# The context's states for both directions from one group, and small products of TensorE placed between large ones

## The diff under test

- The reversed context (slot 1) is gone: its array, its group, its edges. Group 0 now carries both directions: gates of two tiles with two sets of weights (four sets of rows), weights and states twice, with the sums over time taken one way and the other.
- The context goes to the second half of the buffer, so slot 2 goes to the first and waits for no product; slot 3 waits for the context's products.
- The key columns and the value columns of `w_in` land under semaphores of their own, keys first.
- The edge products of slots 0, 2, 3 and 4 are formed together ahead of the first group.
- Gate products, the long sums of slots 3 and 4, the own slot's edge and gate products and the products of the later modulation are put one to six at a time behind single large products.

```diff
--- before.py
+++ after.py
+HB = [1, None, 0, 1, 0, 1]
+EI = [0, None, 1, 2, 3]
+GROUPS = [(0, 0)] + [(sl, g) for sl in (2, 3, 4, 5) for g in range(4)]
+NG = 13
...
-BLOCKS = [(0, 0, 1), (1, 0, 1), (2, 0, 1), (2, 1, 1), (2, 2, 1), (2, 3, 1), (3, 0, 4), (4, 0, 4)]
+BLOCKS = [(0, 0, 1), (2, 0, 1), (2, 1, 1), (2, 2, 1), (2, 3, 1), (3, 0, 4), (4, 0, 4)]
...
+R_NT = [4] + B_NT[1:]
+KW0 = [0] + [GT0[n] + 2 for n in range(1, NG + 1)]
...
-M3 = {n: range(5 * (n - 3), min(5 * (n - 2), NM3)) for n in range(3, 13)}
-M3_MM = {(5, 3): 0, (7, 0): 1, (8, 0): 2, (9, 3): 3, (11, 0): 4, (13, 0): 5}
-LOADS = {3: (6, 7), 4: (8, 9), 5: (10, 11), 6: (12, 13), 7: (14, 15), 10: (16, 17)}
+M3 = {n: range(5 * (n - 2), min(5 * (n - 1), NM3)) for n in range(2, 12)}
+M3_MM = {(3, 3): 0, (6, 0): 1, (7, 0): 2, (8, 2): 3, (10, 0): 4, (11, 3): 5}
+LOADS = {2: (5, 6), 3: (7, 8), 4: (9, 10), 5: (11, 12), 6: (13, 14), 9: (15, 16)}
...
-            if n >= 3:
+            if n >= 2:
                 sp.wait_ge(s_mdl, n - 1)
-            sp.dma_start(out=xg[(n - 1) % 2][:, :, 0:W], in_=xs_d[sl][:, g * W:(g + 1) * W].rearrange("(k p) n -> p k n", p=128)).then_inc(s_xg[(n - 1) % 2], 16)
-
-        for n in range(2):
-            sp.dma_start(out=xg[0][:, :, n * CTX:(n + 1) * CTX], in_=xs_d[n].rearrange("(k p) n -> p k n", p=128)).then_inc(s_xc, 16)
+            sp.dma_start(out=xg[n % 2][:, :, 0:W], in_=xs_d[sl][:, g * W:(g + 1) * W].rearrange("(k p) n -> p k n", p=128)).then_inc(s_xg[n % 2], 16)
+
+        sp.dma_start(out=xg[0][:, :, 0:CTX], in_=xs_d[0].rearrange("(k p) n -> p k n", p=128)).then_inc(s_xc, 16)
...
+        def mod3_part(b, at, j):
+
+            if j == 0:
+                pe.wait_ge(s_m3a, 8 * (b + 1))
+            mm = pe.matmul(at[:, j:j + 1], lhsT=m3acc[b % 2][:, j * 128:(j + 1) * 128], rhs=ones[:, 0:1], start=True, stop=True)
+            if j == 3:
+                mm.then_inc(s_m3ps, 1)
+
+        def gate_waits(b):
+
+            pe.wait_ge(s_mdl, B_LAST[b] + 1)
             if b:
                 pe.wait_ge(s_gg, b)
-            if b >= 6:
-                pe.wait_ge(s_m3, 1 if b == 6 else 4)
-            if g0 == 0:
-                for h in range(4):
-                    for k in range(8):
-                        pe.matmul(PB[7][:, h * 8:(h + 1) * 8], lhsT=w_in[:, k, KCOL + h * 128:KCOL + (h + 1) * 128], rhs=hE[:, sl, k, :], start=(k == 0), stop=(k == 7))
-            pe.wait_ge(s_mdl, B_LAST[b] + 1)
-            for i in range(B_NT[b]):
-                c0 = (4 * g0 + i) * 128
-                for k in range(8):
-                    mm = pe.matmul(PB[7][:, 32 + i * 8:40 + i * 8], lhsT=hTs[sl % 2][:, k, c0:c0 + 128], rhs=wgb[:, sl, k, :], start=(k == 0), stop=(k == 7))
-            mm.then_inc(s_eps, 1)
-
-        def own_gates():
...
+        def own_gate_waits():
+
+            pe.wait_ge(s_win, 256)
             pe.wait_ge(s_gg, NB)
             pe.wait_ge(s_m3, NM3 // 8)
-            for hc in range(8):
-                for k in range(8):
-                    pe.matmul(PB[7][:, hc * 8:(hc + 1) * 8], lhsT=w_in[:, k, 1024 + hc * 128:1024 + (hc + 1) * 128], rhs=hE[:, OWN, k, :], start=(k == 0), stop=(k == 7))
             pe.wait_ge(s_mdl, NGO)
-            for i in range(NT):
-                for k in range(8):
+
+        def own_gate_part(part, parts):
+
+            for x in range(192 * part // parts, 192 * (part + 1) // parts):
+                k = x % 8
+                if x < 64:
+                    hc = x // 8
+                    mm = pe.matmul(PB[7][:, hc * 8:(hc + 1) * 8], lhsT=w_in[:, k, 1024 + hc * 128:1024 + (hc + 1) * 128], rhs=hE[:, OWN, k, :], start=(k == 0), stop=(k == 7))
+                else:
+                    i = (x - 64) // 8
                     mm = pe.matmul(PB[7][:, 64 + i * 16:80 + i * 16], lhsT=hTs[1][:, k, i * 128:(i + 1) * 128], rhs=w_in[:, k, 3072:3088], start=(k == 0), stop=(k == 7))
-            mm.then_inc(s_oin, 1)
+                if x == 191:
+                    mm.then_inc(s_oin, 1)
+
+        def long_sum_part(b, j):
...
+            if j == 0:
+                pe.wait_ge(s_gli, b + 1)
+                pe.matmul(PB[7][:, 160:224], lhsT=triL, rhs=g_nf[:, 0:16, :], start=True, stop=False)
+            else:
+                pe.matmul(PB[7][:, 160:160 + (16 - j) * 4], lhsT=ones, rhs=g_nf[:, j:16, :], start=False, stop=(j == 15))
+            if j == 15:
+                pe.matmul(PB[7][:, 224:228], lhsT=ones, rhs=g_tot, start=True, stop=True).then_inc(s_gD, 1)
 
         def slot_sums(b):
...
+        def between(n, h, v, k):
+
+            at = 2 * (4 * n + h) + v
+            b = BLOCK_OF[n]
+            if b and n == B_FIRST[b] and h == 0 and R_NT[b] == 4:
+                gate_part(b, 8 * v + k, 16)
+            for b16 in (5, 6):
+                a0 = 8 * B_FIRST[b16] - 1
+                if a0 <= at < a0 + 3:
+                    gate_part(b16, 8 * (at - a0) + k, 24)
+                s0 = 8 * B_FIRST[b16] + 5
+                if s0 <= at < s0 + 2:
+                    long_sum_part(b16, 8 * (at - s0) + k)
+            if n == NG - 1 and h < 3:
+                own_gate_part(8 * (2 * h + v) + k, 48)
+            if v and (n, h) in M3_MM and k % 2 == 0:
+                mod3_part(M3_MM[n, h], PB[7][:, 240:244], k // 2)
 
         def k_mm(n, h):
             sl, g = GROUPS[n]
@@ -623,72 +678,98 @@
             if e >= 2:
                 pe.wait_ge(s_kta, e - 1)
             for k in range(8):
-                mm = pe.matmul(PB[e % 2][:, 0:W], lhsT=w_in[:, k, KCOL + h * 128:KCOL + (h + 1) * 128], rhs=hTs[sl % 2][:, k, g * W:(g + 1) * W], start=(k == 0), stop=(k == 7))
+                mm = pe.matmul(PB[e % 2][:, 0:W], lhsT=w_in[:, k, KCOL + h * 128:KCOL + (h + 1) * 128], rhs=hTs[HB[sl]][:, k, g * W:(g + 1) * W], start=(k == 0), stop=(k == 7))
+                if k < 7:
+                    between(n, h, 0, k)
             mm.then_inc(s_kps, 1)
+            between(n, h, 0, 7)
 
         def v_mm(n, t):
             sl, g = GROUPS[n]
             q, c0 = GT0[n] + t, (GT[n] * g + t) * 128
+            if q == 0:
+                pe.wait_ge(s_vw, 128)
             if q >= 2:
                 pe.wait_ge(s_vev, q - 1)
             for k in range(8):
-                mm = pe.matmul(PB[2 + q % 2], lhsT=hTs[sl % 2][:, k, c0:c0 + 128], rhs=w_in[:, k, VCOL:VCOL + 512], start=(k == 0), stop=(k == 7))
+                mm = pe.matmul(PB[2 + q % 2], lhsT=hTs[HB[sl]][:, k, c0:c0 + 128], rhs=w_in[:, k, VCOL:VCOL + 512], start=(k == 0), stop=(k == 7))
+                if k < 7:
+                    between(n, t, 1, k)
             mm.then_inc(s_vps, 1)
+            between(n, t, 1, 7)
...
-        slot_gates(0)
-        for n in range(NG):
-            sl = GROUPS[n][0]
+        for j, sl in enumerate((0, 2, 3, 4)):
             for h in range(4):
+                for k in range(8):
+                    mm = pe.matmul(PB[6][:, (4 * j + h) * 8:(4 * j + h + 1) * 8], lhsT=w_in[:, k, KCOL + h * 128:KCOL + (h + 1) * 128], rhs=hE[:, sl, k, :], start=(k == 0), stop=(k == 7))
+        mm.then_inc(s_edge, 1)
+        gate_waits(0)
+        gate_part(0, 0, 1)
+        k_mm(0, 0)
+        max_T(0)
+        k_mm(0, 1)
+        max_spread(0)
+        k_mm(0, 2)
+        slot_sums(0)
+        k_mm(0, 3)
+        v_mm(0, 0)
+        v_mm(0, 1)
+        for n in range(1, NG):
+            b = BLOCK_OF[n]
+            first = n == B_FIRST[b]
+            for h in range(4):
+                if first and h == 0 and R_NT[b] == 4:
+                    gate_waits(b)
+                if n == NG - 1 and h == 0:
+                    own_gate_waits()
                 k_mm(n, h)
-                if n and h == 3:
+                if h == 3:
                     state_mm(n - 1)
-                if h < GT[n]:
-                    v_mm(n, h)
-                if h == 0 and n in B_FIRST:
-                    max_T(BLOCK_OF[n])
+                if first and h == 1:
+                    max_T(b)
+                if first and h == 2:
+                    max_spread(b)
                 if (n, h) in M3_MM:
-                    pe.wait_ge(s_gg, BLOCK_OF[n] + 1)
-                    mod3_mm(M3_MM[n, h], PB[7][:, 240:244])
-                if h == 1 and n in B_FIRST:
-                    max_spread(BLOCK_OF[n])
-                if h == 2 and n in B_FIRST:
-                    slot_sums(BLOCK_OF[n])
+                    pe.wait_ge(s_gg, b + 1)
+                if h == 3 and n + 1 in (B_FIRST[5], B_FIRST[6]):
+                    gate_waits(b + 1)
+                v_mm(n, h)
+                if first and h == 2 and R_NT[b] == 4:
+                    slot_sums(b)
                 if h == 3 and n == NG - 1:
                     pe.wait_ge(s_gm[0], 1)
                     pe.transpose(PB[7][0:8, 384:512], m_part8, ident).then_inc(s_gm[6], 1)
-                if n and h in (1, 2) and 2 * h <= GT[n - 1]:
+                if h in (1, 2) and 2 * h <= GT[n - 1]:
                     k_T(n - 1, h - 1)
-                if h == 3 and n in B_LAST and n < NG - 1:
```

(118 more changed lines are left out.)

127 lines of the change are left out of this document (53 added, 74 removed).

## The computation

```python
def mlstm_branch(pm, conv_w, conv_b, b_i, b_f, state):
    B, L, _ = pm.shape
    qk = jax.nn.silu(dwconv3(pm[..., :2 * MLSTM_W], conv_w, conv_b, axis=1))
    q, k = qk[..., :MLSTM_W], qk[..., MLSTM_W:]
    vm = pm[..., 2 * MLSTM_W:3 * MLSTM_W]
    gates = pm[..., 4 * MLSTM_W:].astype(jnp.float32).reshape(B, L, 2, N_DIR, MLSTM_HEADS)
    log_i = gates[:, :, 0] + b_i
    log_f = jax.nn.log_sigmoid(gates[:, :, 1] + b_f)
    ...
    h, state = mlstm_chunkwise(both_dirs(heads(q)), both_dirs(heads(k)) * (MLSTM_DH ** -0.5),
                               both_dirs(heads(vm)), dir_gates(log_i), dir_gates(log_f), state)
    ...

def mlstm_chunkwise(q, k, v, log_i, log_f, state):        # per chunk of 128 tokens
        ...
        b_last = b[..., -1]
        g = b_last[..., None] - b + li
        m_new = jnp.maximum(b_last + m, g.max(-1))
        w_old = jnp.exp(b_last + m - m_new)
        w_k = jnp.exp(g - m_new[..., None])
        C = w_old[..., None, None] * C + jnp.einsum('bhs,bhsd,bhse->bhde', w_k, kc, vc)
        n = w_old[..., None] * n + jnp.einsum('bhs,bhsd->bhd', w_k, kc)
...
        hc = ctx * (1 + csc1) + csh1
        pc_m = jnp.einsum('bld,dn->bln', hc, w_in[l][:, 2 * GMLP_W:])
        _, _, ctx_state = mlstm_branch(pc_m, *mparams, zero_state(B))
        hx = x * (1 + sc1) + sh1
        px = jnp.einsum('bld,dn->bln', hx, w_in[l])
        ya = gmlp_mix(px[..., :GMLP_W], px[..., GMLP_W:2 * GMLP_W], ...)
        hb, o_pre, _ = mlstm_branch(px[..., 2 * GMLP_W:], *mparams, ctx_state)
        x = layer_norm(ALPHA * x + g1 * mixer_out(ya, hb, o_pre, ...), ln1_g[l], ln1_b[l])
        f_x = conv_ffn(x * (1 + sc2) + sh2, ...)
        x = layer_norm(ALPHA * x + g2 * f_x, ln2_g[l], ln2_b[l])
```

## The kernel as it stood

| | before |
|---|---|
| time, median of 3 runs | 1245.73 us (1244.88 to 1247.59) |
| profiled execution's own time | 1252.12 us |
| its span, slowest core (core 3) | 1250.5 us |
| spans of the 8 cores | 1229.7 to 1250.5 us |
| mean granted TensorE clock, core 3 | 0.920 |
| TensorE busy over the span | 1062.8 us (85%) |
| VectorE, ScalarE, GpSimd busy | 851.1, 626.7, 636.3 us |
| HBM read | 137.24 MB |

### One profiled run, no edit

How to read it: one execution, slowest core, us unless ns; L and a number is a source line. 1 busy time by engine, 2 the same in 40 slices (tenths; PEclk the granted TensorE clock), 3 DMA queues, 4 the chain that set the end, 5 groups by cost and what they waited for, 6 DMA issues and landing times.

```text
span 1250.5 us, 21337 instructions; the slowest of 8 cores (1229.7 to 1250.5 us)
## 1 busy us (share of the span) xinstructions
PE 1062.8 (85%) x6497; PEld 538.8 (43%) x6497; DVE 851.1 (68%) x1992; ACT 626.7 (50%) x1188; POOL 636.3 (51%) x598
## 2 busy tenths in 40 slices
PE   4578978999899999983347777799999999999995
PEld 0144535445454444432234444344444444444442
DVE  0047765776848777767758886488888888856757
ACT  0057544443435565663658998655666666510000
POOL 1168247007003878774824775655555555435554
PEclk9879888898988999995558998899999999999998
DMA  8969975525100101013223774255664565233342
GB/s 231 219 195 240 219 266 194 194 68 179 59 1 10 43 35 39 30 47 123 68 63 114 173 212 149 94 75 68 79 81 61 68 84 61 48 111 113 101 135 84
DMA packets 105407, 138.63 MB, mean 111 GB/s; under 512 B 50128, under 2 KB 57680, under 8 KB 105296
## 3 DMA queue, kind: packets, MB, share of 16 engines
q1 hardware_dynamic: 52832, 113.56, 27.7%
q0 software_dynamic: 50448, 23.06, 15.4%
q10 hardware_dynamic: 2016, 0.67, 0.3%
HBM read 137.24 MB, written 23.07 MB: 128 GB/s over the span
## 4 chain that ended last, share of the span: by engine, by line
PE 60%; ACT 10%; DVE 10%; issue 8%; DMA 4%; POOL 3%; SPq 3%; DVEq 0%; ACTq 0%; POOLq 0%
PE pball L872 23%; PE pball L914 11%; PE pball L697 7%; PE pball L626 4%; PE pball L635 4%; PE pball L704 3%; ACT s_arena L1163 3%; DMA s_arena<-ctxrT 3%; ACT s_arena L1145 1%; SPq L402 1%; PE pball L839 1%; DVE s_arena L1373 1%; ACT s_arena L1125 1%; DVE s_arena L1371 1%; DVE s_arena L1387 1%
## 5 line engine op out<-in xcount | busy, mean ns | idle before, releaser
L872 PE MATMUL pball<-s_arena 128*128 128x512 bf16 x1344 | 293.5, 382 | 1.8 <-ACT s_arena L1163 1.8
L872 PEld LDWEIGHTS pball<-s_arena 128*128 128x128 bf16 x1344 | 132.1, 98 | 162.3 <-issue 5.9
L1776 POOL TENSOR_SCALAR s_arena<-s_arena,s_mod 128x512 bf16<-128x512 f32 (+1 forms) x144 | 111.7, 789 | 150.1 <-PE pball L635 73.0
L914 PE MATMUL pball<-s_arena 128*128 128x512 bf16 x672 | 145.4, 379 | 0.0
L1201 ACT ACTIVATE s_xt<-pball,s_fcb,s_fcw 128x512 f32<-128x512 f32 x112 | 87.1, 781 | 74.5 <-PE pball L872 74.5
L1885 POOL TENSOR_TENSOR s_arena<-s_xt 128x512 bf16<-128x512 f32 x56 | 71.3, 1273 | 92.6 <-ACT s_xt L1192 89.1
L697 PE MATMUL pball<-s_arena 128*128 128x512 bf16 x512 | 118.3, 383 | 0.0
L626 PE MATMUL pball<-s_arena 128*128 128x512 bf16 (+1 forms) x448 | 114.1, 404 | 0.0
L1688 DVE SCALAR_TENSOR_TENSOR s_xt<-pball,s_fcw,s_xt 128x504 f32<-128x504 f32 x112 | 82.6, 739 | 46.0 <-ACT s_xt L1201 45.1
L635 PE MATMUL pball<-s_arena 128*128 128x512 bf16 x416 | 104.7, 397 | 0.0
L914 PEld LDWEIGHTS pball<-s_arena 128*128 128x128 bf16 x672 | 65.7, 98 | 78.8
(11 more groups left out here) (259 smaller groups left out, 2141.0 us busy)
## 6 DMA issues: line engine op xcount, KB each, us to landing
s_arena<-xoT SPq DMA_DIRECT2D x12, 2048.0 KB, 10.9
s_arena<-w_up POOLq DMA_DIRECT2D x42, 256.0 KB, 5.3
s_arena<-w_ada SPq DMA_DIRECT2D x4, 2048.0 KB, 25.2
s_arena<-w_ada SPq DMA_DIRECT2D x32, 256.0 KB, 4.6
s_arena<-xT SPq DMA_DIRECT2D x4, 2048.0 KB, 10.2
s_xt<-x SPq DMA_DIRECT2D x16, 512.0 KB, 4.8
x1s<-s_arena SPq DMA_DIRECT2D x16, 512.0 KB, 2.9
s_arena<-x1s SPq DMA_DIRECT2D x16, 512.0 KB, 4.0
```

Of the source, the lines that this page charges most:

```text
L872: mm = pe.matmul(PB[2 * ((u + 3) % 4) + w], lhsT=w_up[fc % NWU][:, w, k, :], rhs=h2T[:, k, g * 512:(g + 1) * 512], start=(k == 0), stop=(k ...
L914: mm = pe.matmul(PB[b + hlf], lhsT=gT[fc][:, i * 128:(i + 1) * 128], rhs=w_dn[fc][:, hlf * 512:(hlf + 1) * 512], start=(fc == 0), stop=(fc ...
L1776: ins = pool.tensor_scalar(out=hTs[sl % 2][:, k, g * W:(g + 1) * W], in0=xin[:, k, :], scalar1=mod[:, 8 + k, vec:vec + 1], scalar2=mod[:, ...
```

## Expected

Largely transfers were taken to bound the time up to about 190 us, then TensorE to about 378 us. Savings of 7 (context: 4.9 and 2), 11 (clock) and 2.8 (edges) made 21 us, so 1225 us, between 1212 and 1239.

## On the chip

New time over old: 0.9859, so faster.

| | time, median | ratio to the kernel before, 95% interval |
|---|---|---|
| before | 1245.31 us (1242.39 to 1247.59) | |
| after | 1227.61 us (1225.41 to 1229.51) | 0.9859 (0.9838 to 0.9881) |

The account below looks back on a forecast made before the run.

Parts of the forecast that it names:

- the term for the clock: Five streams of tiny products, each followed by large products at half speed: 5 x 2.2 = 11 us saved by single placing.
- the one for the edge products: Edge products of three slots move ahead of the first group, into time when TensorE waits: 2.8 us saved.
- The first term: At the start, dropping the 1 MB reversed context array saves 4.9 us of transfers at 213 GB/s; the context starts earlier.
- The rest of the removed group: Context stage loses a group, perhaps 12 us; only 2 us counted, as the same transfers feed the latent groups behind.
- The rival, 22 us of weight loads in the open: Tiny products between large ones expose weight loads: some 220 gaps at about 0.1 us, giving 1248 us; slower by over 0.2%: 0.06.

## Looking back

### Why the prediction was right

The forecast was 1225 us between 1212 and 1239, the measurement 1227.6 us against 1245.3 before. The sum was right within 3 us, and there is luck in that: the term for the clock was some 3 us too large, the one for the edge products brought about nothing, and the removed group brought some 2 us more than was counted.

**The main cause is in two parts of nearly equal weight: one context group in place of two, and a TensorE clock that stays up because small products stand singly between large ones.** A kernel with the context half alone (one context group for both directions in the other half of the buffer, no reversed array, the key columns of the weights loaded first, the small products in streams as before) took 1233.8 us, a ratio of 0.9929 (0.9903 to 0.9955), so 8.8 us. With that and the edge products ahead, but all other small products in streams, it took 1235.4 us (0.9920). The single placing then brings 7.8 us more, to 1227.6. The traces agree: the core's own slot starts at 361.4 us before, at 352.8 and 352.0 in these two kernels, and at 345.5 in the changed one (medians of six cores).

**The first term: 1 MB less to load, 4.9 us.** With 1 MB loaded again ahead of the first modulation the changed kernel took 1232.2 us, 4.6 more. The size held. How it comes about was told too simply. The context was to start earlier by about the same 4.9 us; its first product moved from 65.9 to 64.0 us, and without the edge products ahead to 59.0. With the 1 MB put back it moved by 7.2 us and the own slot by 4.2, so the start loses some of its worth on the way. Whether the bytes or the later start carry it was not told apart. One reading was off, without effect on the sum: the 31.81 us are the transfer of the second context array from its issue to its landing, and the first modulation waited 22.7 of them, core 3 of the kernel before:

```profile
POOL s_arena L1776 <- DMA s_arena<-ctxrT: 22.7, 1, 22.7
```

**The rest of the removed group, 2 us.** It is 8.8 - 4.6 = about 4 us, twice what was forecast, though the intervals leave room for 2 as well. It contains whatever else belongs to the context half: no run takes the key columns loaded first, or the other half of the buffer, by itself. The forecast that most of the group would be given back held, though not by the cause it named. In the kernel with the context half alone the first group of the other quarters starts 18.5 us earlier than before (77.2 against 95.7 us) and the second 11.2 us earlier. The first group now takes 26.5 us in place of 19.2, for inside it VectorE now forms the weighted keys of both directions and copies the states of both. On the changed kernel's core 1 the waits between 80 and 106 us read (engine, line waited for: us in total, times, longest):

```profile
DVE s_arena L1463 <- ACT s_arena L1069: 8.5, 2, 5.1
POOL s_arena L1874 <- DMA s_arena<-xoT: 6.3, 2, 5.6
...
PE pball L722 <- DVE s_arena L1504: 4.3, 1, 4.3
```

TensorE waits 4.3 us until VectorE has copied the first direction's states (L1504), whose place the products of the second direction take. The transfers were named as what takes the gain back; in this group it is VectorE's chain. Over the whole stretch from the context's first product to the own slot TensorE stood idle 27.6 us before and 38.2 after (medians of six cores): 10.6 us of the work taken off it came back as waiting.

**The clock, 11 us: the mechanism was right, the term too large.** After a stream of small products the next eight large ones take 3.40 us where eight take 1.73, at a granted clock of 0.56, and that is nearly all at the lower of its two levels. The forecast had five such places, in three groups, at 2.2 us each, and took all of it as saved. In these three groups the large products stood 9.9 us above their full-clock time before, so the cost was sized well; with all small products in streams it is 9.0 us, and in the changed kernel 2.9 (medians of six cores). What is saved is about 7 us, and the kernel with streams was 7.8 us slower. The rest stays at the two long fp32 sums. There the clock still falls in nine of twelve places looked at: on one core the large products between the sums ran at 0.52, after a wait of about 2 us for VectorE's maxima that the placing does not touch. That this wait is what brings the clock down was not tested by itself. With those sums alone back in streams the kernel took 1230.3 us, 2.6 more than the changed one, a difference that its runs do not resolve.

The Trainium skill ("TensorE: Matmul & The Clock Gate", section "What's actually happening") has 1.2 GHz as the default state and activity of the engine as what releases 2.4 GHz. By that rule small products spread among large ones keep the clock; the traces agree for the own gates (1.00 from 327 to 337 us on all eight cores), and for the sums mostly not. Nor does a busy engine alone keep it: in a stream of the long sums the profile has TensorE busy for 4.50 of 4.50 us, and behind it the clock fell to 0.56. Here the measurement decides.

**The edge products ahead, 2.8 us: this step failed.** It said that they move into a time in which TensorE waits, so that their time at the slots is saved. They nearly fit into that wait: in the changed kernel the 128 edge products end at 57.9 to 60.6 us, and the input of the context's gates is complete at 58.2 to 60.0. But then TensorE stood for another 1.3 to 3.9 us on all eight cores (median 2.9), with its input there, waiting for nothing that the profile shows as a releaser. In this stretch a block of 16 KB arrives on the queue for instructions, and the gates start 1.1 to 1.6 us after its end on every core. In a kernel with 32 edge products ahead in place of 128 the gates follow their input by 0.15 us on every core, and in one whose input came 5 to 12 us after the edge products, when that block had arrived 4 us before or earlier, by 0.42 to 0.44. So the stretch goes with instructions that are not there yet when TensorE comes to them so early; no run tests that by itself. Without the edge products ahead the first group of the other quarters starts 3.8 us earlier (77.2 against 81.0, medians), and the own slot 0.8 us later. What is won at the slots is lost at the start.

**The rival, 22 us of weight loads in the open, did not occur.** A small product between large ones costs 26 ns at the own slot's edges, 25 ns in a stream of before. The forecast priced it at about 0.1 us, near the 98 ns that the profile gives as the mean duration of a weight load; that duration is not what it adds. The Trainium skill ("TensorE: Matmul & The Clock Gate", section "Wait — 56ns, not 53.3ns?") gives about 25 ns as the least from one product's start to the next; the trace agrees with its 25 and 26 ns.

### What to carry to other kernels

Streams of tiny products can cost more than their own time. Read the first large set after each of them, and if it takes twice its usual time, put the tiny ones behind large ones: there the bf16 ones cost the same 25 ns, the fp32 ones less than in a stream, and the clock mostly stays up. A wait ahead of a large set often goes with the same low clock and is not mended by placing. Work that is moved "into idle time" at the start has to be checked against the start as it will be after the rest of the change, and also for whether its instructions bring the engine to code that may not have been loaded yet. A stage that is removed may have hidden work of another engine (here VectorE), and that work then shows as waiting.

### What the runs showed of the hardware that was not expected

- With an 8.5 MB load issued on GpSimd's queue, two 2 MB loads on SyncE's queue took 21.5 and 40.1 us to land (median over the changed kernel 12.9), and a 256 KB piece issued behind them 29.7 us. With the 8.5 MB issued four groups later than in the changed kernel the kernel took 20.6 us more: VectorE waited 21.5 us for one such piece and TensorE 15.9 us behind VectorE.
- Two cores of one execution, with the same instructions and nearly the same gap ahead of the sums of slot 3 (3.58 and 3.43 us from the last key product's start), differed in whether the clock fell: the eight large value products there took 2.8 us on core 0 and 1.9 us on core 3, start to start.
- TensorE stood for 0.7 to 3.9 us behind 128 edge products, its input complete, on all eight cores of four kernels (the changed one, the two with streams, and the one with the 8.5 MB later). On each of these 32 it went on 0.8 to 1.6 us after the end of a 16 KB block on the queue for instructions. The page of the changed kernel puts all such transfers at 0.3% of the DMA engines' time, so their share says nothing about what a late one costs.
